# An eight-core decoder kernel: input placement, transposes, late modulation vectors and rotary banks rearranged

## The edit

Six edits. The rows `xo` of block 0 land in a tile `xo0` of their own, at the address of the rotary key remainders `kr_lo`, which are free after the last scores, and both `xo` loads are issued together, without a wait for the last dense product. The four pairs of rotary query transposes use four PSUM banks in place of two, and the first `qm` copy stands after the second of their four evacuations. The transposes of block 1 stand inside the gate and up products of unit 0, ahead of the last three passes, and the eight idle-time matmuls in front of them are gone; ScalarE and VectorE do the first half of the evacuation of these transposes ahead of the silu and the product of unit 0. The first late modulation chunk is loaded and added ahead of the norm of block 1, and the schedule of the others is one ahead; one accumulator moved for that. In the input projection, `rest_wi` of the odd chunk stands behind `rest_h`, and one weight split behind `scale_h`.

```diff
+QRT_BANK = (0, 1, 4, 5)
-ADA_FIRST = [0, 0] + [0, 2] * 9 + [0, 1]
-ADA_THEN = [0, 0] + [2, 1] * 9 + [2, 0]
+ADA_AHEAD = 1
+ADA_FIRST = [0, 0] + [0, 2] * 9 + [0, 0]
+ADA_THEN = [0, 1] + [2, 1] * 9 + [1, 0]
...
+        xo0 = at("xo0", [P, D], F32, 128)
...
-        late_acc = [ada1_acc[:, k, :] for k in range(2)] + [t[:] for t in acc]
+        late_acc = [acc[0][:]] + [ada1_acc[:, k, :] for k in range(2)] + [t[:] for t in acc[1:]]
...
@@ SyncE
                     sp.wait_ge(s_mm[1], HEADS)
                     for row, dst in enumerate((ln_g[0], ln_b[0])):
                         sp.dma_start(dst[:], A["ln"][0, row].partition_broadcast(P)).then_inc(rows_in[0], 16)
+                    sp.dma_start(xo0[:], A["xo"][0]).then_inc(xo_in, 16)
                     sp.dma_start(xa[1][:], A["xo"][1]).then_inc(xo_in, 16)
-                    sp.wait_ge(dense_mm, len(DENSE))
-                    sp.dma_start(xa[0][:], A["xo"][0]).then_inc(xo_in, 16)
@@ TensorE, rotary query transposes
+            pe.wait_ge(qr_rest, 2)
+            pe.wait_ge(kr_done, 1)
             for p in range(HEADS // 2):
-                if p < 2:
-                    pe.wait_ge(qr_rest, 2)
-                else:
-                    pe.wait_ge(qr_copied, p - 1)
                 for e in range(2):
                     for t in range(2):
-                        mm = pe.transpose(ps[:, p % 2, e * 256 + t * P:e * 256 + t * P + P],
+                        mm = pe.transpose(ps[:, QRT_BANK[p], e * 256 + t * P:e * 256 + t * P + P],
...
             pe.wait_ge(q_split, HEADS // 2)
-            pe.wait_ge(qr_copied, HEADS // 2)
-            pe.wait_ge(kr_done, 1)
+            pe.wait_ge(qr_copied, 2)
@@ TensorE, gate_up(u, k)
                     for c in range(4):
                         if b == 0 and c % 2 == 0:
                             pe.wait_ge(ht_split[t], 8 * layer + 2 * k + c // 2 + 1)
+                        if layer == 0 and u == 0 and k == 1 and c == 3:
+                            h_transposes(1, 0, 2)
...
                 for u in range(nt * NF + nt):
-                    if u == 1 and layer == 0:
-                        keep_clock(8, 7)
-                        h_transposes(1, 0, 2)
@@ ScalarE, input projection
+                scale_h(c + 1)
                 if c == KC - 2:
                     split(WT["w_qb", 0])
-                scale_h(c + 1)
@@ ScalarE, rotary query evacuation
                 act.wait_ge(qrt_mm, p + 1)
-                act.activation(qr[:, 2 * p:2 * p + 2, :].rearrange("p h n -> p (h n)"), ps[:, p % 2, :], ACT.Copy)\
+                act.activation(qr[:, 2 * p:2 * p + 2, :].rearrange("p h n -> p (h n)"), ps[:, QRT_BANK[p], :], ACT.Copy)\
                     .then_inc(qr_copied, 1)
-            copy_qm(0)
+                if p == 1:
+                    copy_qm(0)
             copy_qm(1)
@@ ScalarE, feed-forward: round_ht is split in round_ht_first and round_ht_second
+                    if layer == 0 and u == 0:
+                        round_ht_first(1, 0)
                     act.wait_ge(gu_mm, u0 + u + 1)
...
                         if u == 0:
-                            round_ht(1, 0, 2)
+                            round_ht_second(1, 0, 2)
@@ VectorE, input projection
-                rest_wi(2 * j + 1)
                 h_factors(j)
                 rest_h(2 * j)
+                rest_wi(2 * j + 1)
@@ VectorE, norm_half
-                    own(dve.scalar_tensor_tensor(res[t][:, half(k)], xa[t][:, half(k)], ALPHA, ht[t][:, half(k)],
+                    old = xo0 if s + t == 0 else xa[t]
+                    own(dve.scalar_tensor_tensor(res[t][:, half(k)], old[:, half(k)], ALPHA, ht[t][:, half(k)],
@@ VectorE, feed-forward: ht_out is split in ht_first (4 tensor_scalar) and rest_ht (one subtraction each)
+                    if layer == 0 and u == 0:
+                        ht_first(1, 0, 2)
+                        for q in range(2):
+                            rest_ht(1, 0, q)
                     dve.wait_ge(silu_ok, u0 + u + 1)
...
                         if u == 0:
-                            ht_out(1, 0, 2)
+                            for q in range(2, 4):
+                                rest_ht(1, 0, q)
...
-                        done = sum(ADA_FIRST[:u] + ADA_THEN[:u])
+                        done = ADA_AHEAD + sum(ADA_FIRST[:u] + ADA_THEN[:u])
...
             ht_out(0, 0, 6)
+            add_ada1(0)
             for k in range(2):
                 norm_half(1, 0, k, ps[:, 2 + k, :], (y_mm[1], k + 1))
@@ GpSimd
+            pool.wait_ge(fold_mm, folded(("G", 0)))
+            pool.memset(late_acc[0], 0.0).then_inc(acc1_zero, 1)
+            pool.wait_ge(acc1_zero, 1)
+            load_late_b(0, late_b0_in)
+            for k in range(2):
+                load_late(k)
             pool.wait_ge(fold_mm, folded(("C", 0)))
             pool.wait_ge(h_ok[0], 2)
-            for v in range(2, 5):
+            for v in range(3, 5):
                 pool.memset(late_acc[v], 0.0).then_inc(acc1_zero, 1)
             pool.wait_ge(y_mm[1], 2)
-            for v in range(2):
+            for v in range(1, 3):
                 pool.memset(late_acc[v], 0.0).then_inc(acc1_zero, 1)
             pool.wait_ge(acc1_zero, 5)
-            for v in range(5):
-                load_late_b(v)
-            for k in range(4):
+            for v in range(1, 5):
+                load_late_b(v, ab_in)
+            for k in range(2, 5):
                 load_late(k)
```

More of the change, by code:

```diff
@@ L331, in build @@
         ada1_in = [sem(f"ada1_in{s}") for s in range(4)]
-        (c_in, pos_in, small_in, mask_in, ab_in, xo_in, bias_in, stored) = map(
-            sem, "c_in pos_in small_in mask_in ab_in xo_in bias_in stored".split())
+        (c_in, pos_in, small_in, mask_in, ab_in, late_b0_in, xo_in, bias_in, stored) = map(
+            sem, "c_in pos_in small_in mask_in ab_in late_b0_in xo_in bias_in stored".split())
         wq_in = [sem(f"wq_in{s}") for s in range(4)]
@@ L1282, in round_ht, with round_ht_first @@
             def round_ht(t, s, bank):
+                round_ht_first(t, s)
+                round_ht_second(t, s, bank)
+            def round_ht_first(t, s):
                 for q in range(2):
@@ L1287, in round_ht, with round_ht_second @@
                         .then_inc(ht_round[t], 1)
+            def round_ht_second(t, s, bank):
                 act.wait_ge(ht_mm[t], 2 * s + 2)
@@ L1720, in ht_out, with rest_ht, ht_first @@
             def ht_out(t, s, bank):
+                ht_first(t, s, bank)
+                for q in range(4):
+                    rest_ht(t, s, q)
+            def rest_ht(t, s, q):
+                dve.wait_ge(ht_round[t], 4 * s + q + 1)
+                dve.tensor_tensor(ht_lo[:, t, 2 * q:2 * q + 2, :], h_cols[t][:, 2 * q:2 * q + 2, :],
+                                  ht_hi[:, t, 2 * q:2 * q + 2, :].bitcast(F32), ALU.subtract).then_inc(ht_split[t], 1)
+            def ht_first(t, s, bank):
                 if s == 0:
@@ L1723, in ht_out @@
                 dve.wait_ge(ht_mm[t], 2 * s + 1)
[L1724 to L1727, removed]
                 for c in range(4):
@@ L1733, in ht_out @@
                         ins.then_inc(cols_ok[t], 1)
-                for q in range(4):
-                    rest(q)
             def residual(t, s, step):
@@ L1763, in rest_ft, with add_ada1 @@
                                   hi.bitcast(F32), ALU.subtract).then_inc(ft_split, 1)
+            def add_ada1(k):
+                v, kc = divmod(k, KC)
+                if k == 0:
+                    dve.wait_ge(late_b0_in, 16)
+                elif kc == 0:
+                    dve.wait_ge(ab_in, 16 * (len(POOL_VECS) + (5 if v == 5 else 4)))
+                slot = k % 4
+                dve.wait_ge(ada1_in[slot], 16 * (k // 4 + 1))
+                if k:
+                    dve.wait_ge(ada1_used, k)
+                dve.scalar_tensor_tensor(late_acc[v], late_raw[slot], cond[:, kc:kc + 1], late_acc[v],
+                                         ALU.mult, ALU.add).then_inc(ada1_used, 1)
             def feed_forward(layer):
@@ L1767, in feed_forward @@
                 u0 = 2 * NF * layer
[L1769 to L1779, removed]
                 for u in range(nt * NF + layer):
@@ L2045, in load_late, with load_late_b @@
                 pool.dma_start(late_raw[k % 4], A["ada_w"][layer, which, k % KC]).then_inc(ada1_in[k % 4], 16)
-            def load_late_b(v):
+            def load_late_b(v, done):
                 layer, which = DVE_VECS[v]
-                pool.dma_start(late_acc[v][0:1, :], A["ada_b"][layer, which]).then_inc(ab_in, 16)
+                pool.dma_start(late_acc[v][0:1, :], A["ada_b"][layer, which]).then_inc(done, 16)
+            pool.wait_ge(fold_mm, folded(("G", 0)))
[4 more added lines that the diff above has]
+                load_late(k)
             pool.wait_ge(fold_mm, folded(("C", 0)))
             pool.wait_ge(h_ok[0], 2)
-            for v in range(2, 5):
+            for v in range(3, 5):
```

(12 more changed lines are left out.)

## The computation

```python
cond = jax.nn.silu(c)
for i in range(2):
    mod = (cond @ ada_w[i] + ada_b[i])[:, None, :]
    sh_m, sc_m, g_m, sh_f, sc_f, g_f = jnp.split(mod, 6, axis=-1)
    h = x * (1.0 + sc_m) + sh_m
    y = mla_mixer(h, ...) if i == 0 else swa_mixer(h, ...)
    x = layer_norm(ALPHA * x + g_m * y, ln_mix_g[i], ln_mix_b[i])
    h = x * (1.0 + sc_f) + sh_f
    y = (jax.nn.silu(h @ w_gate) * (h @ w_up)) @ w_down
    x = layer_norm(ALPHA * x + g_f * y, ln_ffn_g[i], ln_ffn_b[i])
```

## The kernel as it stood

| | |
|---|---|
| median of 3 runs | 653.85 us (647.74, 704.92, 653.85) |
| the profiled execution's own time | 646.8 us |
| its span | 645.0 us (core 3, the slowest; the fastest core 634.2) |
| TensorE matmul busy | 598.7 us, 93% |
| VectorE busy | 493.8 us, 77% |
| ScalarE busy | 315.1 us, 49% |
| GpSimd busy | 181.0 us, 28% |
| weight and input bytes moved | 153.48 MB, mean 238 GB/s |
| chain that ended last | TensorE 69%, VectorE 11%, DMA 9%, ScalarE 4% |

### Its profile

How to read it: one execution, slowest core, us unless ns; L and a number is a source line. 1 busy time by engine, 2 the same in 40 slices (tenths; PEclk the granted TensorE clock), 3 DMA queues, 4 the chain that set the end, 5 groups by cost and what they waited for, 6 DMA issues and landing times.

```text
span 645.0 us, 8133 instructions; the slowest of 8 cores (634.2 to 645.0 us)
## 1 busy us (share of the span) xinstructions
PE 598.7 (93%) x3065; PEld 489.9 (76%) x3065; DVE 493.8 (77%) x609; ACT 315.1 (49%) x439; POOL 181.0 (28%) x168
## 2 busy tenths in 40 slices
PE   2879998999999998998999999999899999999993
PEld 1768887899989887786878778888665658877882
DVE  6767676576767776779889689986976667999886
ACT  3634645655555554442444433325233547767771
POOL 7000163978898891311111121110000000000000
PEclk9879999999999998998999999999999899999997
DMA  7999652433442566399999999997879942999960
GB/s 199 295 290 295 216 162 89 156 134 129 145 155 95 197 213 243 133 291 322 335 342 329 307 333 298 340 323 267 247 258 286 250 128 101 302 331 344 340 265 33
DMA packets 42230, 153.48 MB, mean 238 GB/s; under 512 B 4384, under 2 KB 16704, under 8 KB 32208
## 3 DMA queue, kind: packets, MB, share of 16 engines
q1 hardware_dynamic: 33616, 123.25, 58.6%
q0 software_dynamic: 8576, 29.73, 14.1%
HBM read 152.44 MB, written 0.52 MB: 237 GB/s over the span
## 4 chain that ended last, share of the span: by engine, by line
PE 69%; DVE 11%; DMA 9%; ACT 4%; SPq 3%; issue 3%; DVEq 0%; ACTq 0%
PE ps L499 18%; PE ps L501 17%; PE ps L500 17%; DMA ada_raw<-in_ada_w 4%; DMA x_c<-in_xt 2%; PE ps L1003 2%; DVE w_lo L1435 2%; PE ps L696 2%; DMA xa<-in_xo 2%; SPq L416 2%; PE ps L922 2%; PE ps L683 1%; PE ps L987 1%; DMA w_raw<-in_w_gu 1%; PE ps L678 1%
## 5 line engine op out<-in xcount | busy, mean ns | idle before, releaser
L1435 DVE TENSOR_TENSOR w_lo<-w_raw,w_hi 128x2048 fp32r<-128x2048 f32 (+1 forms) x77 | 178.9, 2335 | 24.4 <-ACT w_hi L1081 24.0
L1081 ACT ACTIVATE w_hi<-w_raw 128x2048 fp32r<-128x2048 f32 (+1 forms) x77 | 145.8, 1896 | 22.8 <-PE ps L501 14.6
L499 PE MATMUL ps<-w_hi,ht_hi 128*128 128x512 f32 x280 | 113.8, 407 | 1.5 <-DVE ht_lo L1726 1.5
L501 PE MATMUL ps<-w_hi,ht_lo 128*128 128x512 f32 x280 | 109.7, 392 | 0.0
L500 PE MATMUL ps<-w_lo,ht_hi 128*128 128x512 f32 x280 | 109.1, 390 | 0.0
L2025 POOL TENSOR_TENSOR acc<-acc,ada_raw 128x1024 f32<-128x1024 f32 x32 | 86.4, 2700 | 11.7 <-DMA acc<-in_ada_b 9.3
L2045 POOL DMA_DIRECT2D ada_raw<-in_ada_w x48 | 25.4, 529 | 132.9 <-DVE acc L1778 77.5
L499 PEld LDWEIGHTS ps<-w_hi,ht_hi 128*128 128x128 f32 x280 | 52.7, 188 | 12.4 <-issue 2.4
L501 PEld LDWEIGHTS ps<-w_hi,ht_lo 128*128 128x128 f32 x280 | 52.5, 188 | 11.7
L500 PEld LDWEIGHTS ps<-w_lo,ht_hi 128*128 128x128 f32 x280 | 52.7, 188 | 10.7 <-issue 0.7
L499 PE MATMUL ps<-w_hi,ft_hi 128*128 128x512 f32 x128 | 51.8, 404 | 6.5 <-DVE ft_lo L1762 4.4
(11 more groups left out here) (293 smaller groups left out, 1248.2 us busy)
## 6 DMA issues: line engine op xcount, KB each, us to landing
w_raw<-in_w_gu SPq DMA_DIRECT2D x44, 1024.0 KB, 9.4
ada_raw<-in_ada_w POOLq DMA_DIRECT2D x48, 512.0 KB, 8.0
w_raw<-in_w_dn SPq DMA_DIRECT2D x22, 1024.0 KB, 9.6
ada_raw<-in_ada_w SPq DMA_DIRECT2D x32, 512.0 KB, 3.4
ada<-in_ada_w SPq DMA_DIRECT2D x16, 512.0 KB, 10.9
w_raw<-in_w_qkv SPq DMA_DIRECT2D x5, 1024.0 KB, 6.2
w_raw<-in_w_o SPq DMA_DIRECT2D x4, 1024.0 KB, 6.1
wo<-in_w_o SPq DMA_DIRECT2D x4, 1024.0 KB, 17.6
```

Of the source, the lines that this page charges most:

```text
L499: pe.matmul(out, stat[0], mov[0], start=first, stop=False, skip_group_check=True)
L501: return pe.matmul(out, stat[1], mov[0], start=False, stop=last, skip_group_check=True)
L1081: act.activation(w_hi[SLOT[n]][:, 0:width], land[LAND[n]][:, 0:width], ACT.Copy).then_inc(w_rounded, 1)
L1435: dve.tensor_tensor(w_lo[SLOT[n]][:, 0:width], land[LAND[n]][:, 0:width], w_hi[SLOT[n]][:, 0:width].bitcast(F32), ALU.subtract).then_inc(w ...
```

## Measured

Faster: a run takes 0.54% less time than it did.

The changed kernel takes 648.15 us in the median of 20 runs (644.53 to 685.85), the kernel before 651.68 us in 20 (647.21 to 726.72). The ratio is 0.9946, 95% interval 0.992 to 0.9973: a gain of about half a per cent, clear of the noise.

The account below looks back on a forecast made before the run. TensorE, busy for 93% of the span, was taken to bound the kernel; 1.3 + 0.4 + 1.4 + 0.5 = 3.6 us off a profiled 646.8 us gave 643 us. Allowing for slower runs, it forecast 645 us, between 639 and 653.

Parts of the forecast that it names:

- the four terms of the sum: Savings forecast: rotary banks 1.3 us, xo load 0.4, block 1's transposes 1.4, early modulation chunk with input projection order 0.5.
- The late modulation schedule: Second layer's modulation additions on VectorE: the early chunk, together with the input projection's order, gives 0.5 us.
- strongest way to the slower side: Unit 0's early transposes wait for block 1's norm, delayed 1.3 us; early chunk loads delay xo rows and weights some 3 us: about 651 us.
- The four banks: Rotary query transposes before the scores: all run at once, the 1.2 us qm copy wait nearly vanishes; 1.3 us saved in all.
- the whole lead is kept: From the first scores to the kernel's end: all 1.3 us gained by the four banks reaches the end, ratio 0.998.
- The `xo` load: Before block 0's first norm: the last landing of its input rows moves by 0.4 us, out of TensorE's 1.6 us wait.
- the shared queue: At the xo loads: the norm waits for both, and the bytes ahead of them in the queues stay.
- The transposes of block 1: Moved into unit 0: eight clock-keeping matmuls (0.95 us) go and part of the 1.5 us remainder wait is covered; 1.4 us together.
- a weight buffer freed sooner: Behind block 1's moved transposes: VectorE frees the buffer sooner, its 6.96 us load starts sooner, so the 1.4 us gain is kept.
- The input projection: Its new order shares 0.5 us with the early modulation chunk; the projection waits for its loads, not for VectorE.

## Review

### Why the prediction was right in its total and wrong in its sum

The forecast was 645 us and 3.6 us less than before; measured were 648.15 us and a ratio of 0.9946, which is 3.5 us of the kernel before's 651.68. That the two savings agree is luck: of the four terms of the sum one was found where it was expected, and the largest ones of the outcome were not in it. By the mean of the eight cores' spans, the sharper measure here (in brackets two standard errors), the change saves 2.4 us, from 641.1 (0.5) to 638.7 (0.7). The runs of the changed kernel are from another series, which makes its differences uncertain by about 1 us more.

**The main cause is one that the sum did not have.** The late modulation schedule, by which VectorE adds up the second layer's modulation vectors between the feed-forward's work, was given 0.5 us together with the order of the input projection. In fact it holds two terms of 2 to 3 us. The gain: in the last two units of the first feed-forward three additions of 1.2 to 1.3 us stood on VectorE ahead of the remainders that TensorE needed, and TensorE waited 2.8 us on all eight cores; the new schedule has one addition there and no wait. The kernel before with this end alone changed lost 2.8 us of its mean core span (641.1 to 638.3), as much as the whole change. The same end, shortened in the changed kernel with the start of its schedule put back, was worth 2.9 us (639.3 to 636.4). The slowest core's time alone is too noisy for this: its ratio to the kernel before was 0.9988 (0.9938 to 1.0038) in the first case, and went from 0.9994 (0.9952 to 1.0035) to 0.9897 (0.9842 to 0.9952) in the second. The step that failed is that the modulation part is a small term: the prediction stopped at the start of the feed-forward, although the diff changes the last entries of both tables.

**The same part gives most of it back.** The chunk that is added early moves the schedule ahead by one, and at unit 3 VectorE now needs a chunk whose load can only be issued after unit 1's addition. On the slowest core that load took 17.6 us beside the weight loads, with the DMA at 1.00 of its share, and VectorE, in order, held back the product that TensorE needed: TensorE waited 5.3 us, and for the 3.9 us behind the wait the granted clock was 0.53, nearly all of it at the lower level, 1.2 GHz. On the other cores the waits for that product came to 0 to 6.3 us, 2.8 in the mean of all eight. With the start put back and the short end kept, the mean core span was 636.4 us, 2.3 us less than in the changed kernel, and the stretch from unit 1 to unit 4 took 29.3 us in place of 31.7. The prediction named the early chunk as its strongest way to the slower side and put the kernel there at 651 us, 6 us over its forecast, though the delays that it named, 1.3 us of block 1's norm and some 3 us of the `xo` rows and weights, add up to 4.3. The first of them is real but small: TensorE waited 0.8 to 2.0 us for that norm on three of the eight cores, and up to unit 1 the changed kernel takes 17.4 us against 16.9 with the chunk at its old place. The `xo` rows were not held up that one could see: the stretch to the first norm's transposes took 18.5 us in the changed kernel and 18.4 with the chunk at its old place. The greater part, VectorE's place in line, was not in the prediction.

**The four banks: right in place, not shown at the end.** The forecast was 1.3 us off TensorE's waits, and the first scores did start 1.3 us earlier in every kernel that had them. With the banks alone the mean core span fell by 0.7 us (0.8), and the time of the slowest core had a ratio of 1.0002 (0.9961 to 1.0044), which neither shows nor excludes a gain of 1.3 us. On the slowest core of that kernel's profile the next wait, 5.6 us for the gate, ends by GpSimd's additions, for which SyncE's loads waited 80.5 us between 150 and 245 us, so a lead of TensorE is waited away there. The prediction's claim that the whole lead is kept is the doubtful step; what of it is lost stays open. Of the 64 profiled cores 30 run from the last attention product to the first norm's transposes in the shortest time, 16.1 us, and wait for no such load there.

**The `xo` load: forecast 0.4 us, nothing seen.** Cores run from the last attention product to the first norm's transposes in 16.1 us at best with the old order of the loads and with the new. From the first `xo` issue to the last landing it took 12.4 us in the mean with either order: the loads land together behind the traffic ahead of them, even where one was issued 2.8 us later. The prediction had the shared queue right and the 0.4 us wrong.

**The transposes of block 1: forecast 1.4 us, measured 0.2.** With these transposes put back alone, the stretch from the first gate product to unit 1 took 17.6 us in place of 17.4. Without the added modulation chunk the early transposes save 0.6 us there, 16.9 us against 17.5, on every core. The eight clock-keeping matmuls (0.95 us) did go, but the wait for the remainders, which the move was to cover in part, only went from 1.5 us to 1.3 in three pieces; why the rest of the 0.95 us does not show is open. By unit 4 no gain is left (45.9 and 46.2 us from the first gate product on, against 45.1 to 46.3 without the move), so the claim that a weight buffer freed sooner keeps it failed too.

**The input projection** may be worth more than its share of the 0.5 us. Over all profiled cores the first values product starts at 96.0 us (0.4) with the new order and at 96.8 us (0.6) with the old. The prediction held that the projection waits for its loads and not for VectorE. No run has the new order alone.

Added up in mean core span: all parts but the modulation saved 1.8 us (639.3 against 641.1), where the prediction gave 3.1 us to the banks, the `xo` load and the transposes alone. With the 2.8 us of the short end on top that makes 636.5 us, and 636.4 were measured with both; the changed kernel, which has the early start too, stands 2.3 us above that. What stays open is how much of the early start's cost is the place in line and how much the additional load on busy DMA queues; putting the one chunk behind unit 3's product was not tried.

### What to carry to other kernels

When a diff shifts a schedule, read both of its ends in the trace: work with no deadline that stands in an in-order engine ahead of work with one can cost most of its length there (here three additions, 4.05 us, made a wait of 2.8 us), and a chunk taken earlier needs its load earlier too, while the buffers and the DMA may not allow it. Price a wait on the slowest core by what ends it: a lead of TensorE ahead of a wait that ends by another engine's loads is worth nothing there. With eight cores and a slowest core that changes from run to run, compare the mean of the core spans and the length of stages; here half a per cent showed there with 7 runs of each variant (plus or minus 1.0 us), while the slowest core's time had plus or minus 2.4 and 3.1 us.

### What the runs showed of the hardware

- The same wait of TensorE, 2.8 us, was followed on one core by 4.5 us at a granted clock of 0.62 (15 passes), on another core of the same execution by 1.00 (15 passes in 3.2 us). Of the 24 profiled cores with this wait thirteen took 37.7 us from unit 17 to unit 21, nine 39.1 to 39.3 and two 40.2; without the wait it was 34.9 to 36.2 us. So the clock behind a wait of 2.8 us adds nothing, some 1.5 us or 2.5 us. The price of a wait is therefore a range.
- A 512 KB load issued by GpSimd lands in 8.5 us in the median of the changed kernel's slowest core. Issued behind two 1 MB weight loads and two 512 KB row loads it took 17.6 us there, and 11.6 to 18.2 us over the eight cores.
- GpSimd's scaling of a 128x1024 tile took 5.16 us beside VectorE's weight subtractions; the 222 scalings of the kernel before that overlap none took 1.17 us in the mean, the 34 that do took 2.33. The long one stands in the chain that ended last on the slowest core of the kernel with the banks alone, since GpSimd paced the loads.
